# A hybrid attention and mixture-of-experts block: the second token tile is routed one step earlier, the first expert tile's work moves into the last token tile's chain, and running sums become scans

### Which function is being tuned?

```python
def hier_moe(h, ...):                          # h: (1, 512, 1024)
    p_g = softmax(h @ w_rg + b_rg)             # 4 groups
    pg_top, g_idx = top_k(p_g, 1)
    le_sel = (h @ w_re + b_re) of that group   # 4 experts in it
    pe_top, e_idx = top_k(softmax(le_sel), 2)
    wts = pg_top * pe_top / sum(pe_top)
    a, u = h @ w_gate[e], h @ w_up[e]          # 1024 -> 256
    hid = silu(a) * u * wts
    return hid @ w_down[e]                     # 256 -> 1024, summed over both experts

x = x + w_out @ concat(rms_norm(o_A), rms_norm(o_B))
x = x + hier_moe(rms_norm(x))
```

### What does the change do?

Token tile 1's router, choice and ranks move one attention step forward (logits at step 12 instead of 13, ranks at 13 instead of 14), so its rows are scattered one step sooner. The load of expert tile 0's rows goes ahead of the load of expert 2's down weights. Expert tile 0's eight transposes, which stood behind the last token tile's router, now stand ahead of that tile's last output projections, in two other banks (bank 3 and 2); ScalarE reads them before the last tile's squares. The last token tile's router no longer runs in two halves with other work between, and its bank is the one that the transposes use. Three of the eight contraction steps of expert tile 0's gate and up products run between that router and the last ranks; before, two ran behind the ranks. On VectorE three four-step running sums (and maxima) become one scan each, the overflow arithmetic goes ahead of expert tile 0's hidden product, and expert tile 1's turned rows are read ahead of expert tile 0's right half of the output.

```diff
-        LOGITS_AT = {9: 0, 13: 1, 15: 2}
-        RANKS_AT = {10: 0, 14: 1}
+        LOGITS_AT = {9: 0, 12: 1, 15: 2}
+        RANKS_AT = {10: 0, 13: 1}
+        EB = [bank[3], bank[2]]
...
# SP
             load_gu(2, 2)
+            sp.wait_ge(s_disp[0], 16 * TOP * 2)
+            sp.dma_start(xg[0], x_dram[0:P, :]).then_inc(s_xg[0], 16)
             for half in range(2):
                 sp.wait_ge(s_pv[half], MU)
             load_dn(2, 2)
-            sp.wait_ge(s_disp[0], 16 * TOP * 2)
-            sp.dma_start(xg[0], x_dram[0:P, :]).then_inc(s_xg[0], 16)
...
# ACT
             last_squares(3)
+            for b in range(2):
+                act.wait_ge(s_et, b + 1)
+                for k in range(4 * b, 4 * b + 4):
+                    last = nc.scalar.activation(xT[0][:, k, :], EB[b][:, (k - 4 * b) * P:(k - 4 * b + 1) * P], ACT.Copy,
+                                                scale=cols[:, C_FFN + k:C_FFN + k + 1])
+                last.then_inc(s_ee, 1)
             top_exps(2)
             x1_squares(T - 1)
             h2_rows(T - 1)
-            (the same eight reads, from the turning banks)
...
# DVE
-            def running(a, b, op):
-                for shift in (1, 2, 4, 8):
-                    nc.vector.tensor_copy(b[:, 0:shift], a[:, 0:shift])
-                    link(nc.vector.tensor_tensor(b[:, shift:E], a[:, shift:E], a[:, 0:E - shift], op))
-                    a, b = b, a
+            def running(b, a, op):
+                link(nc.vector.tensor_tensor_scan(b, table(K_ONE), a, 0.0 if op == ALU.add else float(-FAR), ALU.mult, op))
...
-            tile_tags(0)
             dve.wait_ge(s_counted, 1)
             nc.vector.tensor_copy(counts, bank[4][:, 0:E]).then_inc(s_countr, 1)
             extras_out()
+            overflows_out()
             hidden(0)
             hidden_read(0)
-            overflows_out()
             slots_out()
+            tile_tags(0)
+            x_read(1)
+            tile_tags(1)
             right_y(0)
-            for g in range(1, 3):
-                x_read(g)
-                tile_tags(g)
+            x_read(2)
+            tile_tags(2)
             places_out()
...
# PE
             side_turn(("ms", 1, T - 1))
+            pe.wait_ge(s_xg[0], 16)
+            pe.wait_ge(s_mx, 2 * MU)
+            for b in range(2):
+                for i, v in enumerate(four(xg[0], b)):
+                    last = nc.tensor.transpose(EB[b][:, i * P:(i + 1) * P], v, ident)
+                last.then_inc(s_et, 1)
             last_projection(0, 3)
             last_projection(1, 3)
+            side_turn(("h2", T - 1, 0))
+            side_turn(("h2", T - 1, 1))
             ranks(2)
-            side_turn(("h2", T - 1, 0))
+            router(T - 1)
             pe.wait_ge(s_lm, 4)
             (the last ranks' first part)
-            router(T - 1, (0,))
-            side_turn(("h2", T - 1, 1))
-            router(T - 1, (1,))
-            for b in range(2):
-                side_turn(("early", 0, b))
-            (the last ranks' closing product)
...
-            gate_up(0, range(2))
+            gate_up(0, range(3))
+            last_ranks()
             counted()
-            gate_up(0, range(2, KD))
+            gate_up(0, range(3, KD))
             hid_turns(0)
             down(0)
             x_turns(1)
```

More of the change, by code:

```diff
@@ L276, in build @@
         s_pad, s_over = sem("first_places_padded"), sem("overflow_dispatched")
-        s_first = sem("first_tile_turned_read")
+        s_et, s_ee = sem("early_rows_turned"), sem("early_turns_read")
         s_wgu = [sem(f"w_gate_up_in{r}") for r in range(RING)]
@@ L305, in build @@
             order += SIDE_TURNS.get(s, [])
-        order += [("ms", 1, T - 1), ("h2", T - 1, 0), ("h2", T - 1, 1), ("early", 0, 0), ("early", 0, 1)]
+        order += [("ms", 1, T - 1), ("h2", T - 1, 0), ("h2", T - 1, 1)]
         turn = {key: n for n, key in enumerate(order)}
-        BY_ACT = ("k", "q", "nak", "naq", "early")
+        BY_ACT = ("k", "q", "nak", "naq")
         def bank_read(p):
@@ L343, in build @@
         group = {key: n for n, key in enumerate(groups)}
-        ROUTER_AT = {9: 0, 12: 1}
-        LOGITS_AT = {9: 0, 13: 1, 15: 2}
-        RANKS_AT = {10: 0, 14: 1}
+        LOGITS_AT = {9: 0, 12: 1, 15: 2}
+        RANKS_AT = {10: 0, 13: 1}
         LAST_Q = PAIRS - H // 2
@@ L884, in _ @@
                     na_scaled(n_)
-                if e in (11, 15):
-                    top_exps((11, 15).index(e))
+                if e in (11, 14):
+                    top_exps((11, 14).index(e))
                 if e in (8, 11, 14):
@@ L907, in load_x @@
                 if g == 3:
-                    act.wait_ge(s_tp, turn["early", 0, 1] + 1)
+                    act.wait_ge(s_et, 2)
                 if g > 3:
@@ L1280, in extras_out @@
                 link(nc.vector.tensor_tensor(wanted, wanted, table(K_MOST), ALU.min))
-                link(nc.vector.tensor_copy(sum_a, wanted))
-                running(sum_a, sum_b, ALU.add)
+                running(sum_a, wanted, ALU.add)
                 link(nc.vector.tensor_tensor(sum_a, sum_a, wanted, ALU.subtract))
                 link(nc.vector.tensor_tensor(max_a, table(K_FROM), sum_a, ALU.subtract))
-                running(max_a, max_b, ALU.max)
-                link(nc.vector.tensor_tensor(f_start, max_a, sum_a, ALU.add))
+                running(max_b, max_a, ALU.max)
+                link(nc.vector.tensor_tensor(f_start, max_b, sum_a, ALU.add))
                 link(nc.vector.tensor_tensor(f_blocks, table(K_END), f_start, ALU.subtract))
@@ L1297, in overflows_out @@
                     link(nc.vector.scalar_tensor_tensor(x_tmp, x_rows, bound + 1.0, x_tmp, ALU.is_gt, ALU.add))
-                link(nc.vector.tensor_copy(x_start, x_tmp))
-                running(x_start, x_end, ALU.add)
-                link(nc.vector.tensor_copy(x_end, x_start))
+                running(x_end, x_tmp, ALU.add)
                 link(nc.vector.tensor_tensor(x_start, x_end, x_tmp, ALU.subtract))
@@ L1612, in side_turn @@
                     transposes(key, four(x_sb[:, t, :], b))
-                if kind == "early":
-                    pe.wait_ge(s_xg[0], 16)
-                    transposes(key, four(xg[0], b))
             def out_projection(key, part):
@@ L1656, in router @@
                         pe.wait_ge(s_cnt, t)
+                    if b == 0 and t == T - 1:
+                        pe.wait_ge(s_ee, 2)
                     for k in range(4 * b, 4 * b + 4):
@@ L1732, in _ @@
                     out_projection(GROUP_AT[s], 1)
+                if s == 12:
+                    router(1)
                 if s == PAIRS - 1:
@@ L1742, in _ @@
                 na_values(s)
-                if s in ROUTER_AT:
-                    router(ROUTER_AT[s])
+                if s == 9:
+                    router(0)
                 if s in RANKS_AT:
@@ L1756, in _, with last_ranks @@
             nc.tensor.matmul(KB_OF[T - 1][:, 32:32 + E], ident, pads, start=False, stop=False)
-            router(T - 1, (0,))
-            side_turn(("h2", T - 1, 1))
-            router(T - 1, (1,))
-            for b in range(2):
-                side_turn(("early", 0, b))
-            pe.wait_ge(s_sel, T)
-            nc.tensor.matmul(KB_OF[T - 1][:, 32:32 + E], konst[:, K_TRI:K_TRI + P], sels[:, T - 1, 0:E],
-                             start=False, stop=True).then_inc(s_rank, 1)
+            def last_ranks():
+                pe.wait_ge(s_sel, T)
+                nc.tensor.matmul(KB_OF[T - 1][:, 32:32 + E], konst[:, K_TRI:K_TRI + P], sels[:, T - 1, 0:E],
+                                 start=False, stop=True).then_inc(s_rank, 1)
             def counted():
@@ L1787, in gate_up @@
                     if g == 0:
-                        for b in range(2):
-                            pe.wait_ge(*bank_read(turn["early", 0, b]))
-                        pe.wait_ge(s_mx, 2 * MU)
+                        pe.wait_ge(s_ee, 2)
                     else:
```

### What does the profiler show before the change?

How to read it: one execution, slowest core, us unless ns; L and a number is a source line. 1 busy time by engine, 2 the same in 40 slices (tenths; PEclk the granted TensorE clock), 3 DMA queues, 4 the chain that set the end, 5 groups by cost and what they waited for, 6 DMA issues and landing times.

```text
span 491.7 us, 7310 instructions
## 1 busy us (share of the span) xinstructions
PE 447.2 (91%) x2614; PEld 218.9 (45%) x2614; DVE 216.5 (44%) x695; ACT 145.3 (30%) x336; POOL 149.6 (30%) x161
## 2 busy tenths in 40 slices
PE   5999999999999999999999998887978999959982
PEld 2554544544555565555555555641423333313320
DVE  2123644543665645454555758657811222203310
ACT  1321522325454556553344435230000000100000
POOL 1150688876299930000001110230610111101121
PEclk9999999999999999999999999959997999979997
DMA  8999990005200000086000177988399999998442
GB/s 325 381 421 368 403 404 13 1 0 200 83 1 0 2 1 1 1 342 258 0 18 28 47 254 279 370 297 321 89 353 397 399 379 373 390 410 293 138 65 38
DMA packets 27881, 100.08 MB, mean 204 GB/s; under 512 B 3392, under 2 KB 4928, under 8 KB 27456
## 3 DMA queue, kind: packets, MB, share of 16 engines
q1 hardware_dynamic: 22224, 86.74, 45.9%
q0 software_dynamic: 3888, 8.41, 7.2%
q10 hardware_dynamic: 1728, 4.40, 2.3%
HBM read 75.35 MB, written 29.97 MB: 214 GB/s over the span
## 4 chain that ended last, share of the span: by engine, by line
PE 78%; DMA 9%; DVE 6%; issue 3%; ACT 1%; POOL 1%; POOLq 0%; DVEq 0%; ACTq 0%
PE bank L1462 21%; PE bank L1805 11%; PE bank L1632 10%; PE bank L1446 7%; PE bank L1833 6%; PE bank L1551 6%; DMA arena<-in_w_dn 5%; PE bank L1534 5%; PE bank L1497 3%; DMA slot_rows<-arena,small 2%; PE bank L1575 2%; DMA arena<-slot_rows 1%; PE bank L1642 1%; PE bank L1658 1%; PE bank L1782 1%
## 5 line engine op out<-in xcount | busy, mean ns | idle before, releaser
L1462 PE MATMUL bank<-arena 128*128 128x512 f32 (+1 forms) x256 | 111.5, 586 | 5.8 <-DVE arena L982 5.8
L1805 PE MATMUL bank<-arena 128*32 (+1 forms) x704 | 83.1, 624 | 1.6 <-DVE arena L1366 1.3
L1462 PEld LDWEIGHTS bank<-arena 128*128 128x128 f32 x256 | 48.4, 195 | 54.0 <-issue 54.0
L1446 PEld LDWEIGHTS bank<-arena 128*128 128x128 f32 (+1 forms) x356 | 42.9, 140 | 36.7 <-issue 33.9
L1446 PE MATMUL bank<-arena 128*128 128x128 f32 (+1 forms) x356 | 51.4, 277 | 3.7 <-ACT arena L757 1.9
L1632 PE MATMUL bank<-arena 128*128 128x512 f32 x112 | 54.1, 605 | 0.6 <-issue 0.6
L689 POOL DMA_INDIRECT out<-arena x11 | 17.0, 1545 | 112.4 <-DVE arena L1389 96.4
L1833 PE MATMUL bank<-arena 128*32 128x512 f32 (+1 forms) x352 | 42.6, 628 | 7.4 <-DMA arena<-in_w_dn 6.4
L1805 PEld LDWEIGHTS bank<-arena 128*32 128x32 f32 x704 | 22.4, 114 | 52.5 <-issue 51.8
L1053 DVE COPY arena<-bank 128x512 f32<-128x512 f32 (+2 forms) x64 | 35.7, 580 | 20.5 <-PE bank L1446 20.5
L562 POOL TENSOR_SCALAR small<-small 128x1 f32<-128x1 f32 x16 | 3.6, 223 | 121.4 <-DVE small L1092 71.8
(11 more groups left out here) (208 smaller groups left out, 495.0 us busy)
## 6 DMA issues: line engine op xcount, KB each, us to landing
arena<-in_w_gu SPq DMA_DIRECT2D x16, 2048.0 KB, 18.4
arena<-in_w_dn SPq DMA_DIRECT2D x16, 1024.0 KB, 16.6
slot_rows<-arena SPq DMA_DIRECT2D x1, 13364.0 KB, 51.3
arena<-slot_rows ACTq DMA_DIRECT2D x8, 514.0 KB, 7.6
arena<-in_w_out SPq DMA_DIRECT2D x2, 2048.0 KB, 7.7
arena<-in_x_turned SPq DMA_DIRECT2D x4, 512.0 KB, 7.3
arena<-in_x SPq DMA_DIRECT2D x4, 512.0 KB, 13.1
arena<-in_w_in_k SPq DMA_DIRECT2D x1, 2048.0 KB, 14.6
```

The lines of the kernel that those rows point to most:

```text
L1446: last = nc.tensor.transpose(TPB[p % 2][0:s.shape[-1], b * P:(b + 1) * P], s, ident)
L1462: last = nc.tensor.matmul(product_bank(i)[:, 0:width], hT[:, t, k, :], w[:, k, :], start=(k == 0), stop=(k == KD - 1))
L1805: last = nc.tensor.matmul(GU[g % 2][BLK * b:BLK * (b + 1), :], xT[g % 2][:, k, BLK * b:BLK * (b + 1)], w, start=(k == 0), stop=(k == KD - 1))
```

### What were the times without the change?

| | before |
|---|---|
| median of 3 runs | 489.4 us (486.7 to 490.58) |
| span of the profiled execution | 491.7 us |
| PE busy | 447.2 us (91%) |
| DVE busy | 216.5 us (44%) |
| ACT busy | 145.3 us (30%) |
| POOL busy | 149.6 us (30%) |
| HBM traffic | 214 GB/s over the span |
| chain that ended last | PE 78%, DMA 9%, DVE 6%, issue 3% |

### Faster or slower?

The kernel now needs 0.95% more time.

The kernel after takes 493.88 us (493.26 to 495.87 in 4 runs), beside 488.05 us for the kernel before in the same series; the ratio is 1.0095, with a 95% interval of 1.0054 to 1.0136. Over 25 runs in the series of the experiments the kernel before had a median of 489.57 us (486.29 to 493.42). So the change made the kernel slower by about one per cent, 4.3 to 5.8 us.

The account below looks back on a forecast made before the run. The start of the weight stream for experts 6 to 15, set by the second expert tile, was taken to bound the kernel. Terms summed to between 3 us less and 3 more, likeliest 1.5 less: 488 us, range 482 to 494.

Parts of the forecast that it names:

- the arrival of expert tile 0's rows: Ahead of the last token tile's projections: rows, before at about 320.5, should land at 313 to 315 us.
- the term for the transposes and the wait: Last token tile's chain: two microseconds of transposes plus a wait for the first tile's rows, 4 us added.
- The bound: End set by when the weight stream for experts 6 to 15 starts, that is by the second expert tile.
- The gain by better order: Behind the moved transposes in the last token tile's chain: better ordered routing gives back 3 us.
- up to 2 us more: Expert tile one's gap costs up to 2 us of slow clock.
- the 2.5 us of the shorter scans: Queue ahead of the second expert tile: the scans shorten it by some 2.5 us.
- The gain by the earlier overflow scatter: Overflow scatter goes out about 8 us sooner; its traffic leaves the busy stretch, counted as 1 to 2 us.
- 6.98 us wait for rows: Wait in the kernel before that the forecast ascribed to the overflow scatter, beside a cold product of 8.82 us.
- the 6.7 us of the forecast: Overflow scatter's wait and cold product: most of it only lengthens the later wait for weights; 1 to 2 us counted.
- The case named as the strongest way to the other side: Rows still land at 317 us or later; last tile, scatter and stream all shift, time 493 us.

### Why was the prediction wrong?

The forecast was a gain of 1.5 us; the kernel lost 4.3 to 5.8 us. The main cause of the slowdown: the change makes TensorE wait 8.03 us for the rows of expert tile 0 inside the last token tile's chain, on which everything later hangs. With the transposes put back behind the router and all else of the change kept, the kernel took 485.92 us instead of 493.88; with the transposes left in their new place but fed with rows that had long been there, it took 486.44 us. The kernel before took 489.57 us beside these two, so without the wait the change is a gain of 3 to 4 us.

- The step that failed is the arrival of expert tile 0's rows, and with it the term for the transposes and the wait: 4 us were added for them, and the last projections start 9.03 us later (320.60 instead of 311.57). The forecast put the rows at 313 to 315 us, for a scatter sent one step sooner and a load that overtakes one weight load. The scatter's second half did go out 5.7 us sooner (302.63 instead of 308.35) but landed only 2 us sooner (312.72 instead of 314.67): 10.1 us instead of 6.3 us from issue to landing, with 4 MB of weights just issued and the DMA engines full. The load took 6.1 us more, against 5.8 us before, so the rows were there at 318.84, while TensorE had been ready at 310.81. With the two lengths of the kernel before they would have been there at 314.8. With 2 MB of those weights issued behind the rows the wait fell to 3.98 us: the scatter landed 1.4 us sooner and the load took 3.4 us. The scatter still took 8.7 us in that run, though the DMA share was down to 0.48 from 308 to 312 us, so the weights in front explain it in part and the rest stays open. The Trainium skill, DMA: Bandwidth & Descriptors, section "Issuing engines are not separate DMA queues", says that transfers issued by SyncE, ScalarE and GpSimd run on the same 16 DMA engines and interleave there. As far as sharing goes these runs agree: GpSimd's scatter landed 1.4 us sooner when 2 MB of SyncE's loads went behind it.
- A second cost within this step was left out: the wait lets TensorE's clock fall. The granted clock was 0.67 and then 0.50, and the four projections behind the wait took 3.36 us instead of 1.98.
- The bound held. The forecast said that the end is set by when the weight stream for experts 6 to 15 starts, that is by the end of expert tile 1's gate and up products. In five profiles (a second one of the kernel before, the kernel after and three variants of it) the stream's start moved between 353.04 and 360.74 us, and the time from there to the last down product stayed within 116.8 and 119.4 us. In the first profile of the kernel before that time was 124.4 us; why is not shown. One reading was too narrow: the forecast named the rows of expert tile 1, but TensorE turns expert tile 2's rows as well before expert tile 1's products, and waited for those last (0.21 us at 345.47 in the kernel before, 0.52 us at 343.45 with the transposes behind the router).
- The gain by better order was put at 3 us, and no run shows so much. In the kernel after, the way from the last projections to the last ranks fell by 0.39 us, with 1.4 us of slow clock in it, and the way from the last ranks to the last scatter's first half by 1.60 us (4.30 to 2.70 us), where ScalarE's exponentials no longer stand behind its eight reads. With the transposes behind the router the first way fell by 1.97 us (11.44 to 9.47 us), but the second stayed at 4.35 us. So it is 2 us in each of the two, and 3.4 us in the first if the slow clock is taken out.
- The sum of the forecast does not come out of its terms. 1 to 2 us less, 4 us more, 3 us less and up to 2 us more make between 1 us less and 2 us more, and not 1.5 us less; only with the 2.5 us of the shorter scans counted on top does it come near.
- The whole sum of the kernel after, against the first profile of before: the last projections start 9.03 us later (the wait of 8.03, the transposes, less an arrival 0.76 us sooner), the way to the last ranks takes 0.39 us less, that to the last scatter 1.60 us less, scatter and load 1.86 us less (16.86 to 15.00 us), and expert tile 1 takes 1.39 us more on a low clock (10.00 to 11.39 us; up to 2 were forecast). That makes 6.6 us at the stream's start, 4.9 us against the second profile of the kernel before, whose expert tile 1 was itself slower (10.83 us). The medians differ by 4.3 us (25 runs of before) to 5.8 us.
- The gain by the earlier overflow scatter (1 to 2 us) was not seen. The scatter was forecast to go out 8 us sooner; it started at 344.65 instead of 346.23 us, since the chain ahead of it had moved. With the wait gone and the transposes in their new place it starts at 338.12 us, and the forecast was right there. The "6.98 us wait for rows" was the way of the load from issue to landing; TensorE waited 4.90 us of it, and the 6.7 us of the forecast are these and 1.8 us of slow products. The wait did vanish in the kernel after, but a second profile of the kernel before had only 0.67 us of it. Whether 1 to 2 us come of it cannot be told: from the stream's start to the last down product it took 116.8 and 119.4 us in the two runs without the long wait, and 118.5 us in that second profile.
- The scans do what was said, and more: each of the three running sums is one instruction of 0.19 us, where 1.1 to 1.5 us stood before with the copies around it. In the kernel after they are off the path: VectorE has the slots at 343.56 us and then waits 6.43 us for expert tile 1's transposes. In the kernel before TensorE waited only 0.47 us for VectorE in front of expert tile 1's products.
- The case named as the strongest way to the other side, rows at 317 us or later and a time of 493 us, is what happened: 318.84 us and 493.88 us. It was not the case by which the forecast of 488 us went.

### What carries over to other kernels?

When work that waits for a DMA is moved into another engine's in-order chain, compare the landing time of the data with the time at which that engine gets there, in the queue state of the new moment; a transfer sent sooner need not land as much sooner when weights have just been issued in front of it (here 5.7 us sooner sent, 2 us sooner landed). A filler that can wait belongs behind the work on which the end hangs, not in front of it: here the same transposes waited 8.03 us in front of the last tile's projections and 0.41 us behind its router. And work that is moved must be priced at the clock that it will get in its new place: three contraction steps took 2.78 us at full clock and 5.35 us at half.

### What did the runs show of the hardware?

- A scatter of 256 rows of 4,112 bytes (1.05 MB in two halves), from the second half's issue to landing, took 10.1 us in the kernel after, with 4 MB of weight loads issued 1.4 to 3.7 us ahead of it, and 8.7 us with 2 MB of these moved behind it. It took 6.3 us in the kernel before, where the same 4 MB had been issued 7 to 10.5 us ahead, although the DMA share was 1.00 to 1.03 from 306 to 314 us there too. The last token tile's scatter took 6.2 us while the DMA share fell to 0.44 (with the transposes put back behind the router, 326.23 to 332.46 us).
- TensorE's granted clock went from 1.00 through 0.67 to 0.50, the 1.2 GHz level, in a wait of 8.03 us. It was 0.55 from 320 to 324 us, behind transposes and projections that began at 318.84, and 1.00 from 324 us on. It also fell without such a wait: with the transposes fed with rows that had long been there it was 0.79 from 316 to 320 us and 0.50 from 320 to 324 us, with TensorE busy for all of both stretches; what ran before the fall were mostly products of 16 and 20 columns.
